# Row-to-feature turns of the later tiles by transposing DMAs in place of TensorE transposes

### What does this kernel compute?

```python
z = x @ w_in                                   # u, v, gb, gc, xin, 512 wide each
v = layernorm per head of 128 (v)
a = u * (masked 128x128 position mix of v + b_s)
cx = gc * xin
b = gb * (causal depthwise conv, width 3, of cx)
x = layernorm(ALPHA * x + concat(a, b) @ w_out)          # norm 0
q = x @ w_q                                    # 4 heads of 256
p = softmax(q @ mem_k.T / 16)
x = layernorm(ALPHA * x + (p @ mem_v) @ w_mem_o)         # norm 1
f = (silu(x @ w_gate) * (x @ w_up)) @ w_down
x = layernorm(ALPHA * x + f)                             # norm 2
```

### What was edited?

In tiles of index 5 to 15 (`s.dma`), each of the three turns of a part becomes one transposing DMA, issued on ScalarE's queue, from the row buffer straight to the feature buffer; TensorE transposes and the copy out of the bank go. The ScalarE copy of x to a row after norm 0, and its turn with it, now stand behind two gate and up steps in the program, in all tiles but the first. The order of matmuls around the readers is changed: one `f` step is moved behind the input projections of v, the last `d` group has 13 steps and the others 3, and the scores may take two pairs of banks. The features of the input of tiles 6 to 15 are cast by a DMA from memory to memory during the convolution stage of the tile before, and loaded as bf16 by SyncE's queue later.

```diff
@@ -142,6 +142,7 @@
 
 NKF = 22
 NA, NB = 4, 3
+TDMA = 5
 TURN = {"in_v": 2, "out0": 2, "out1": 2}
 TURN.update({"in_c%d" % m: 2 for m in range(4)})
 TURN.update({"gu%d" % j: 2 for j in range(11)})
@@ -227,6 +228,7 @@
     sv_o = dout("sgu_v_sample", [64, 512])
 
     wsc = nc.dram_tensor("wsc", [len(pnames), 128, 4096], BF16, kind="Internal").ap()
+    xsc = nc.dram_tensor("xsc", [128, 4096], BF16, kind="Internal").ap()
     fsc = nc.dram_tensor("fsc", [6, 128, 4096], BF16, kind="Internal").ap()
     frow = {"qk0": 0, "qk1": 1, "vw0": 2, "vw1": 3, "sk": 4, "sv": 5}
     seqs = piece_plan(NT)
@@ -347,6 +349,7 @@
             s.P, s.bP = Pf[j % 2][:, :], [buf("Pf%d" % (j % 2))]
             s.yst = "yst%d_%d" % (t % 2, j)
             s.sample = False
+            s.dma = t >= TDMA
             return s
 
         def sample_sub():
@@ -361,6 +364,7 @@
             s.P, s.bP = Pf[0][0:64, :], [buf("Pf0")]
             s.yst = "ysts"
             s.sample = True
+            s.dma = False
             return s
 
 
@@ -476,8 +480,15 @@
             op("sync", lambda e: e.dma_start(out=xbuf[i][:, j, :], in_=xp[t * 512 + j * 128:t * 512 + (j + 1) * 128, :]),
                writes=[buf("xb%d_%d" % (i, j))] + ([buf("vwst%d" % (j // 2))] if t == 1 else []), dma="x%d_%d" % (i, j))
 
+        def cast_xT(t):
+            op("gpsimd", lambda e: e.dma_start(out=xsc, in_=xT[t]), writes=[buf("xsc")], dma="xsc")
+
         def load_xT(t):
             i = t % 2
+            if t > TDMA:
+                op("sync", lambda e: e.dma_start(out=F[i][:].rearrange("p a b -> p (a b)"), in_=xsc), reads=[buf("xsc")],
+                   writes=[buf("F%d_%d" % (i, j)) for j in range(4)], dma="xH%d" % i)
+                return
             op("gpsimd", lambda e: e.dma_start(out=F[i][:].rearrange("p a b -> p (a b)"), in_=xT[t]),
                writes=[buf("F%d_%d" % (i, j)) for j in range(4)], dma="xT%d" % i)
 
@@ -514,13 +525,19 @@
                                                           op0=ALU.mult, op1=ALU.add),
                reads=[s.bx, bR, buf("lnb%d" % li)], writes=[s.bx])
 
-        def ln_full(s, li):
+        def ln_full(s, li, now):
             ln_rstd(s, li)
             ln_scale(s, li)
             ln_shift(s, li)
+            if now:
+                x_row(s)
+
+        def x_row(s):
             SP = s.SP
             s.row, s.brow = take_row()
             op("scalar", lambda e, r=s.row: e.activation(out=r[0:SP, :], in_=s.x[0:SP], func=AF.Copy), reads=[s.bx], writes=[s.brow])
+            if s.dma:
+                turn_dma(s, s.F0, [s.bF0], "tx%d" % s.j)
 
 
         def to_feat(src, b_src, SP, dst, b_dst):
@@ -533,11 +550,17 @@
                reads=[bb], writes=b_dst)
             give(bb)
 
+
+        def turn_dma(s, dst, b_dst, stream):
+            op("scalar", lambda e, r=s.row: e.dma_start(out=dst, in_=r[0:s.SP, :], transpose=True), reads=[s.brow], writes=b_dst, dma=stream)
+
         def x_to_feat(s):
+            if s.dma:
+                return
             to_feat(s.row, s.brow, s.SP, s.F0, [s.bF0])
 
 
-        def proj_resid(s, pcs, src, b_src, li):
+        def proj_resid(s, pcs, src, b_src, li, now=True):
             SP = s.SP
             for half in range(2):
                 rg, brg = pcs[half]
@@ -548,7 +571,7 @@
                     mm(bk[0:SP, :], src[:, kc, :], rg[:, kc * 512:(kc + 1) * 512], n == 0, n == 7, [b_src[kc]] + brg, [bb])
                 resid_half(s, bk, bb, half, li)
                 give(bb)
-            ln_full(s, li)
+            ln_full(s, li, now)
 
 
         def in_v(s, pc):
@@ -708,6 +731,9 @@
             give(*bb2)
 
         def p_to_feat(s):
+            if s.dma:
+                turn_dma(s, s.F1, s.bF1, "tp%d" % s.j)
+                return
             to_feat(s.row, s.brow, s.SP, s.F1, s.bF1)
 
         def sample_q(s):
@@ -1020,14 +1046,16 @@
             v_stats(subs[0])
             v_stats(subs[1])
             v_norm(subs[0])
-            f(1, True)
+            late = prev[0].dma
+            if not late:
+                f(1, True)
             in_v(subs[2], pc)
             v_norm(subs[1])
             v_stats(subs[2])
             in_v(subs[3], pc)
             v_stats(subs[3])
             v_norm(subs[2])
-            f(1, True)
+            f(1 + late, True)
             v_norm(subs[3])
             if smp:
                 in_v(ss, pc)
@@ -1036,6 +1064,8 @@
             if smp:
                 v_norm(ss)
             f(1)
+            if TDMA <= t < NT - 1:
+                cast_xT(t + 1)
             for m in range(4):
                 in_c(t, m, use_piece("in_c%d" % m), smp)
                 step()
@@ -1049,8 +1079,9 @@
 
             pc = [use_piece("out0"), use_piece("out1")]
             for j in range(4):
-                proj_resid(subs[j], pc, subs[j].F1, subs[j].bF1, 0)
+                proj_resid(subs[j], pc, subs[j].F1, subs[j].bF1, 0, False)
                 f(2)
+                x_row(subs[j])
                 if j:
                     x_to_feat(subs[j - 1])
             if smp:
@@ -1062,7 +1093,7 @@
                 cast_ahead(n)
 
             d = down_half(prev, 0)
-            zone[0], pairs[0] = (6,) if smp_f else (6, 7), (4,)
+            zone[0], pairs[0] = ((6,) if smp_f else (6, 7), (4,)) if smp_f or not subs[0].dma else (range(4, 8), (4, 6))
             pc = [use_piece("qk0"), use_piece("qk1")]
             scores(subs[0], pc)
             x_to_feat(subs[3])
@@ -1086,21 +1117,22 @@
             proj_resid(subs[0], pc, subs[0].F1, subs[0].bF1, 1)
             p_to_feat(subs[3])
             d = down_half(prev, 1)
-            d(5)
+            share = (3, 3, 3, 13) if subs[0].dma else (5, 6, 5, 6)
+            d(share[0])
             if smp:
                 sample_softmax(ss)
             proj_resid(subs[1], pc, subs[1].F1, subs[1].bF1, 1)
-            d(6)
+            d(share[1])
             x_to_feat(subs[0])
             proj_resid(subs[2], pc, subs[2].F1, subs[2].bF1, 1)
-            d(5)
+            d(share[2])
             x_to_feat(subs[1])
             if smp:
                 p_to_feat(ss)
             proj_resid(subs[3], pc, subs[3].F1, subs[3].bF1, 1)
             if smp:
                 sample_o(ss)
-            d(6)
+            d(share[3])
             if smp:
                 sample_mo(ss)
             zone[0], pairs[0] = range(8), (0, 2, 4, 6)
```

### Where does the old version spend its time?

How to read it: one execution, slowest core, us unless ns; L and a number is a source line. 1 busy time by engine, 2 the same in 40 slices (tenths; PEclk the granted TensorE clock), 3 DMA queues, 4 the chain that set the end, 5 groups by cost and what they waited for, 6 DMA issues and landing times.

```text
span 3440.7 us, 49391 instructions; the slowest of 8 cores (3410.1 to 3440.7 us)
## 1 busy us (share of the span) xinstructions
PE 3246.6 (94%) x16482; PEld 1531.5 (45%) x16808; DVE 1948.8 (57%) x3428; ACT 898.6 (26%) x1687; POOL 333.0 (10%) x355
## 2 busy tenths in 40 slices
PE   5687999999989999999999999999999999999998
PEld 2443444444444444445344444444444444444443
DVE  4453554755646467555465656656564665656453
ACT  1421323223122221322223223222322323232220
POOL 1111101101001010010000101000010100001000
PEclk9999999999999999999999999999999999999999
DMA  9899799578574745445345453545445354644443
GB/s 165 143 232 196 156 226 227 157 205 219 188 175 153 203 157 196 153 171 197 114 161 194 147 197 140 196 166 197 152 155 198 139 202 153 208 152 155 176 149 123
DMA packets 95751, 601.52 MB, mean 175 GB/s; under 512 B 10992, under 2 KB 13168, under 8 KB 35408
## 3 DMA queue, kind: packets, MB, share of 16 engines
q1 hardware_dynamic: 82272, 507.17, 41.9%
q0 software_dynamic: 11808, 87.17, 16.0%
q10 hardware_dynamic: 1424, 4.02, 0.4%
HBM read 620.58 MB, written 71.18 MB: 201 GB/s over the span
## 4 chain that ended last, share of the span: by engine, by line
PE 77%; DMA 8%; DVE 6%; issue 4%; ACT 3%; SPq 0%; POOL 0%; DVEq 0%; ACTq 0%; POOLq 0%
PE bank L332 75%; DMA ringA<-wpk 2%; DMA ringB<-wsc 2%; PE bank L530 2%; DVE st L567 2%; ACT Pf L690 1%; DVE mv L569 1%; ACT F L583 1%; DMA xbuf<-x_prompt 1%; DMA wsc<-ringA 1%; DMA fsc<-xbuf 1%; DMA ringA<-wsc 1%; DVE xbuf L803 1%; DVE nmx L687 1%; ACT L690 1%
## 5 line engine op out<-in xcount | busy, mean ns | idle before, releaser
L332 PE MATMUL bank<-feat,ringB 128*128 128x512 bf16 x5516 | 1250.0, 381 | 14.5 <-DMA ringB<-wpk 5.4
L332 PEld LDWEIGHTS bank<-feat,ringB 128*128 128x128 bf16 x5632 | 551.2, 98 | 676.8 <-issue 25.8
L332 PE MATMUL bank<-ringB,hT 128*128 128x512 bf16 x2627 | 609.6, 382 | 18.0 <-DMA ringB<-wsc 14.0
L778 DVE TENSOR_TENSOR hT<-bank,scr 128x512 bf16<-128x512 f32 x352 | 238.1, 690 | 497.2 <-PE bank L332 280.7
L332 PE MATMUL bank<-ringA,F 128*128 128x512 bf16 x1927 | 447.0, 382 | 28.2 <-DMA ringA<-wpk 17.2
L500 POOL TENSOR_TENSOR rs<-ve,mhalf 128x1 f32<-128x1 f32 (+1 forms) x195 | 219.7, 1127 | 2461.9 <-DVE ve L498 2444.0
L332 PE MATMUL bank<-feat,ringA 128*128 128x512 bf16 x1995 | 452.8, 380 | 5.2 <-DMA ringA<-wpk 2.6
L523 ACT ACTIVATE row<-xbuf 128x1024 bf16<-128x1024 f32 x128 | 135.3, 1057 | 1061.6 <-DVE xbuf L513 1061.6
L332 PEld LDWEIGHTS bank<-ringB,hT 128*128 128x128 bf16 x2696 | 260.4, 98 | 325.4 <-issue 29.5
L332 PE MATMUL bank<-ringA,feat 128*128 128x512 bf16 x1449 | 336.6, 383 | 45.4 <-DMA ringA<-wpk 19.9
L332 PEld LDWEIGHTS bank<-ringA,F 128*128 128x128 bf16 x1984 | 192.0, 98 | 249.6 <-issue 34.8
(11 more groups left out here) (118 smaller groups left out, 1834.3 us busy)
## 6 DMA issues: line engine op xcount, KB each, us to landing
ringB<-wsc SPq DMA_DIRECT2D x205, 1024.0 KB, 6.2
ringA<-wsc SPq DMA_DIRECT2D x103, 1024.0 KB, 7.5
ringA<-fsc SPq DMA_DIRECT2D x62, 1024.0 KB, 11.4
ringB<-wpk POOLq DMA_DIRECT2D x34, 1024.0 KB, 14.6
xbuf<-x_prompt SPq DMA_DIRECT2D x64, 512.0 KB, 9.3
y_prompt<-xbuf SPq DMA_DIRECT2D x64, 512.0 KB, 3.3
ringA<-wpk POOLq DMA_DIRECT2D x22, 1024.0 KB, 20.7
ringB<-wsc SPq DMA_DIRECT2D x25, 768.0 KB, 6.6
```

Of the source, the lines that this page charges most:

```text
L332: op("tensor", lambda e: e.matmul(out, lhsT=lhsT, rhs=rhs, start=start, stop=stop), reads=reads, writes=writes)
L778: op("vector", lambda e: e.tensor_tensor(out=hT[:, f, :], in0=bu, in1=sg[:, 0:512], op=ALU.mult), reads=[bbu, bsg], writes=[b_hT[f]])
```

### What were the times without the change?

| | |
|---|---|
| time, median of 3 runs | 3440.57 us (3437.0 to 3442.65) |
| profiled execution, its own time | 3442.24 us |
| its span (slowest core) | 3440.7 us |
| TensorE busy | 3246.6 us, 94% |
| VectorE busy | 1948.8 us, 57% |
| ScalarE busy | 898.6 us, 26% |
| GpSimd busy | 333.0 us, 10% |
| chain that ended last | TensorE 77%, DMA 8%, VectorE 6%, issue 4%, ScalarE 3% |
| DMA | 601.52 MB, 175 GB/s on average |

### What happened to the run time?

New time over old: 0.996, so close to no change.

The changed kernel takes 3423.24 us (median of 19 runs, lowest 3410.95) against 3442.84 us for the kernel before on the same chips. The ratio is 0.996, 95% interval 0.9942 to 0.9978. The gain is real, but small: 14 us by the ratio and 20 us by the medians; single executions of the changed kernel go up to 3451 us. Executions in which the four cores of one die ran at a much lower granted clock (0.81 to 0.95 against 0.97 to 0.99) are left out of this and of all later ratios, and where there was no other, only the other four cores are compared.

What follows compares the result with a forecast made beforehand. The prediction took TensorE to bound the stage where the change acts: 3440.6 us less 81 for transposes removed plus 12 for new waits gives 3372 us, range 3348 to 3432.

Steps and rivals of the forecast that it cites:

- TensorE bounds the late tiles: Late tile, 50 us stretch: TensorE busy 49.74 us at granted clock 1.00, so work leaving it leaves the time.
- 81 us off for 1056 transposes of 76.5 ns: Tiles six to sixteen: 1056 of 1560 transposes leave TensorE at 76.5 ns each, saving 81 us.
- The copies of ScalarE that go: Tiles six to sixteen: as many eviction copies leave ScalarE as transposes leave TensorE, 1056.
- the 12 us for new waits: Allowance for ScalarE held while issuing and weight loads beside the transposes, about 1 us a tile.
- 19 us of matmuls: Before the reader of the last x after the second norm: 84 matmuls of 0.227 us, 19 us.
- a chain of 6 us on VectorE and ScalarE: Last x after the second norm: 1.28 + 1.28 + 1.06 us plus residual, statistics and power, about 6 us.
- 13 us for the DMA: Last x after the second norm: some 13 us left for its transposing DMA, expected to be covered mostly.
- a few us of wait: Last tile: only 12 us stand ahead of the reader, so a few us of wait.
- a plain load: Yardstick for the 256 KB transposing DMA, whose duration was not known: a plain 1 MB load lands in 6.2 us.
- the forecast's road to "slower": Transposing DMAs land late or hold ScalarE's queue; 1 us at each of 132 turns gives 3490 us; slower 0.15.
- the cast of x to memory and back is off the path: Features of x: their cast through memory was taken to be off the path, with no term in the sum.

### Why was the prediction right in direction and wrong in size?

**Right: TensorE bounds the late tiles, and the transposes taken from it are worth their own time.** The forecast took 81 us off for 1056 transposes of 76.5 ns. With all turns put back on TensorE, and the rest of the change kept, a late tile (index 8 to 14) takes 198.0 us; with eleven of the twelve turns by DMA an undisturbed one takes 191.3 us, 6.7 us less, which is just the 88 transposes that it lacks. The rate is confirmed where nothing waits. The copies of ScalarE that go are 132 (1687 instructions before, 1555 after), one for each turn, and not as many as the transposes.

**Wrong, and the main cause of the small gain: the transposing DMAs land later than the matmuls that read them need them, above all the last turn of a tile.** The term of the sum that failed is the 12 us for new waits, about 1 us a tile. In the mean of the eight cores TensorE waits 38.6 us for turns, 24.7 of them for the last turn of a tile in the late tiles and at the end, and 52 of the 81 us are lost. The forecast set 19 us of matmuls against a chain of 6 us on VectorE and ScalarE, and left 13 us for the DMA. The 19 us were about right (18.1 measured). The chain was not 6 but 11.2 us: VectorE needs 6.55 us for each part, TensorE comes with a new one every 6.0 us, and eight residual and statistics steps of the down matmuls (2.47 + 2.46 us) stand in front of the first, so the backlog is still there at the last part. With four down steps between the parts in place of three the chain fell to 6.6 to 8.8 us, which shows it. In the changed kernel 18.1 less 11.2 left 6.9 us, and the DMA took 6.3 to 9.7 us in 44 of 56 late tiles and 11.0 to 15.4 us in the other 12. The gate then waited up to 3.0 us, or 3.7 to 8.3 us, and behind a wait of 7.6 us the granted clock was 0.5 in a stretch of 4 us. In the last tile, where the forecast had "a few us of wait", it waited 6.6 to 7.8 us. An earlier issue did not help: with four down steps between the parts and ten behind the last the ratio to before was 1.0016, since the landings came later still, after more than 10 us in 39 of 56 late tiles. Putting this one turn back on TensorE, with 6.7 us more work for it, took the kernel from 3423 to 3401.8 us (ratio to before 0.9884 against 0.996), the mean of the eight cores from 3401.4 to 3365.7 us, and TensorE's waits for turns from 38.6 to 11.6 us. These numbers show the cause.

**Wrong: the landing judged by a plain load.** The forecast compared the 256 KB turn with a 1 MB load that lands in 6.2 us. A turn goes out as 1056 packets, mostly of 256 bytes. It lands in 3.0 us at best and about 6 us in the median, but up to 39 to 49 us beside the casts in the tile of index 5, where its packets went about one for one with the packets of the weight queue (433 against 449 in 20 us). In late tiles that is not the reason: the last turn of an ordinary tile moved no packet in 4 us while weights moved, and then 842 of them in 1 us. Its landings of 11 us and more had no more weight packets beside them than the others, but each had a single one of 4.1 to 7.4 us; in the others the longest took 0.5 to 2.6 us. What counts is not its bytes but what the other queues have in flight. The Trainium skill ("DMA: Bandwidth & Descriptors", Latency and other measured facts) gives an effective rate of 261 GB/s for a DMA transpose, measured on one kernel with a non-contiguous middle dimension, and an estimate from that is 1 us for 256 KB. The 842 packets in 1 us, 0.21 MB, are near that rate, but even the shortest landing here was 3.0 us. Its Rules for kernel authors say that DMAs issued from different engines share the same 16 DMA engines and interleave. This trace agrees: in those 20 us packets of the weight, cast and turn queues took 58.9, 22.6 and 2.9% of the same 16 engines' time. The row there that a transpose beside ordinary DMAs "needs nothing" stands among rules on corruption; for time, these runs show that it matters (3488 us with a casting DMA beside the turns, 3423 with it moved).

**Wrong: the cost at two single places.** Before against after, the mean of the cores lost 52 us of the 81: 21 us in the late tiles (index 8 to 14), 14 us in index 5, 13 us in the sample tile, 2 us in index 7, 5 us in the last, less 3 us won in the first five. The turns themselves lost more: with all of them on TensorE, and the new order of matmuls and the new cast kept, four cores took 9.5 us less than before in the mean, so of the 28.6 us gained in the mean only some 19 are the turns'. In index 5 the casts of the sample group's weights meet the first turns; one issue holds ScalarE's queue for 14 to 23 us on every core, turns land after up to 49 us, and with the casts moved away the tile fell from 214.6 to 197.0 us. This was the forecast's road to "slower", as a rule for every turn; it came true once per core, and on two cores again with issues of 5 to 13 us. The sample tile has 4.6 us from the order and the cast alone (240.2 against 235.6 us, with the turns on TensorE), and the turns by DMA gave nothing back there (240.8); why is open.

**Wrong: that the cast of x to memory and back is off the path.** With the x features cast straight into place, all else as changed, the kernel took 3488 us, 1.4% over before. The cast runs then in front of the scores, among the turns. Without moving it to the convolution stage and through memory the turns are no gain at all; which of the two matters was not measured.

**Not in the forecast: the slowest core of eight.** Late landings fall on single cores and tiles. Before, the slowest core was 11 us over the mean of the eight in the profiled execution, in the changed kernel 19 us (11 to 41 over all its executions, 25 in the middle). The metric takes the slowest, so 8 us more of the gain are lost there. With the last turn on TensorE the cores ran from 3350.1 to 3404.7 us, and two tiles of one core, 33 us over the others, set the time.

### What carries over to other kernels?

A transposing DMA that feeds a saturated TensorE gives back just the transposes' time, but only where its reader stands well behind the longest landing, counted from the real issue with any backlog of the engines in front of it. Read the landing beside the loads that will be in flight, not by its bytes, and keep casting DMAs out of the stretches where turns are issued: here they made landings of 39 to 49 us. A turn that can't be covered is better left on TensorE: here one of twelve, left there, was worth more than half a per cent.

### What did the runs show of the hardware?

- A transposing DMA of 128x1024 bf16 takes 1.25 us to issue on ScalarE's queue, and 3.0 us at the least to land. The issue itself can block: 14 to 23 us in the changed kernel, up to 36 us with the cast beside it, and ScalarE's work behind it waits. Every issue of over 5 us in these two kernels came while at least one earlier turn had not landed, but most issues behind such a turn took under 1.7 us (20 of 21 on core 0 of the changed kernel).
- With turns in flight, the longest packet of the weight queue (8 KB) past 1500 us took 5.5 to 9.0 us on the eight cores, up to 17 us with the cast beside them; with all turns on TensorE it took 2.9 to 3.4 us on four cores, and with the last turn of a tile alone on TensorE at most 3.8 us on five of eight. At such a time the share of the DMA engines was 0.06 to 0.17, that of one to three of 16, so it looks as if a straggler ends the landing; that both stand on the same engine was not read. What slows such a packet was not found.
